# Mixture of experts in the order of their loads, with small units for the light experts

## The edit

The experts run in the order of their loads, which VectorE counts and ranks; a rank's expert number is written to BUSY, and the DMA queue's engine reads it before it fetches the weights. There are still 19 units in a layer, now in eight groups that are gathered together. In a tuple (rank, place, size, offset), size 2 is a unit with 128 slots in three passes and size 1 one with 64 slots: the high parts of its tokens fill 64 columns of the stationary matrix and the low parts the other 64, two passes (by the high and the low weights) form all four products, and the halves of the result are added afterwards by ScalarE and VectorE. Ranks 0 to 6 have 128 slots, ranks 7 to 15 have 64. The units with offset 128 (the tokens beyond 128 of ranks 0, 1 and 2) run in fp32 on the ring's slots, with no split of their weights. Casts and subtractions of a layer's weights do not begin ahead of that layer's ranks.

```diff
-NU = NE + 3
+GROUPS = [[(0, 0, 2, 0), (0, 2, 2, 128)], [(7, 0, 1, 0), (3, 2, 2, 0), (8, 1, 1, 0)],
+          [(1, 0, 2, 0), (1, 2, 2, 128)], [(9, 0, 1, 0), (4, 2, 2, 0), (10, 1, 1, 0)],
+          [(2, 0, 2, 0), (2, 2, 2, 128)], [(11, 0, 1, 0), (5, 2, 2, 0), (12, 1, 1, 0)],
+          [(13, 0, 1, 0), (6, 2, 2, 0), (14, 1, 1, 0)], [(15, 0, 1, 0)]]
+UNITS = [(g, *unit) for g, members in enumerate(GROUPS) for unit in members]
+NU = len(UNITS)
+FIRST = [sum(len(m) for m in GROUPS[:g]) for g in range(len(GROUPS) + 1)]
+def pieces(g):
+    if len(GROUPS[g]) == 2:
+        return [(0, 2 * P, 2), (2 * P, 4 * P, 2)]
+    if len(GROUPS[g]) == 3:
+        return [(0, 2 * P, 1), (2 * P, 4 * P, 2)]
+    return [(0, P, 1)]
+def gather_turns(u):
+    g = UNITS[u + 1][0] + 1 if u + 1 < NU else len(GROUPS)
+    if g == len(GROUPS):
+        return None, [], False
+    n, i = len(GROUPS[g - 1]), u + 1 - FIRST[g - 1]
+    return g, range(KD * i // n // 2 * 2, KD * (i + 1) // n // 2 * 2), i == n - 1
...
+            n = KD * 4 * P
+            v.XS = [a.take(KD, 4 * P, at=n * i, whole=ARENA_R) for i in range(2)]
+            v.XW = [a.take(KD, 4 * P, at=n * i) for i in range(2)]
+            v.mem = a.take(TT, D, at=n)
+            a.at = 2 * n
             v.HR = a.take2(TT, D)
-            v.SIL = [a.take(FE) for _ in range(2)]
+            v.SIL = [RT[:, FE * i:FE * (i + 1)] for i in range(2)]
+            v.HID32 = a.take(4, P, at=a.at)
+            v.HIDS = a.take(4, 2, 64, at=a.at, whole=ARENA_R)
...
+        def copies(layer, g, k, copy):
+            for a, b, n in pieces(g):
+                src = banks[bank_of("moe", layer, "in", g, k)][:, a:b].rearrange("p (a i s) -> p i a s", i=2, s=64)
+                dst = MO.XS[g % 2][:, k, a:b].rearrange("p (i a s) -> p i a s", i=2, s=64)
+                if n == 1:
+                    src, dst = banks[bank_of("moe", layer, "in", g, k)][:, a:b], MO.XS[g % 2][:, k, a:b]
+                copy(dst, src)
...
+                if u["rank"]:
+                    layer, o = u["rank"]
+                    if (layer, o) not in numbers:
+                        sp.wait_ge(vector.sem, vector.at("moe", layer, "ranked"))
+                        numbers[layer, o] = eng.value_load(BUSY[0:1, o:o + 1], min_val=0, max_val=NE - 1)
+                    src = u["pick"](numbers[layer, o])
...
-                def gather(p, ks):
-                    n = min(2, NU - 2 * p) * P
+                def gather(g, ks):
                     for k in ks:
-                        b = next_bank(*key, "in", p, k)
-                        pe.wait_ge(vector.sem, vector.at(*key, "one_hot", p))
+                        b = next_bank(*key, "in", g, k)
+                        pe.wait_ge(vector.sem, vector.at(*key, "one_hot", g))
+                        o = banks[b][:, :].rearrange("p (a i s) -> p i a s", a=4, i=2)
                         for i, part in enumerate((MO.HR.hi, MO.HR.lo)):
                             for t in range(TT):
-                                last = eng.matmul(banks[b][:, i * T:i * T + n], part[:, t, k * P:(k + 1) * P],
-                                                  MO.S[:, t, 0:n], start=t == 0, stop=t == TT - 1)
-                        last.then_inc(sums.sem, sums.up(*key, "in", p, k))
-                        frees(b, vector if k % 2 else scalar, *key, "in", p, k)
+                                last = eng.matmul(o[:, i, :, :], part[:, t, k * P:(k + 1) * P],
+                                                  MO.S[:, t, :], start=t == 0, stop=t == TT - 1)
+                        last.then_inc(sums.sem, sums.up(*key, "in", g, k))
+                        frees(b, vector if k % 2 else scalar, *key, "in", g, k)
+                def slot_weights(g):
...
-                    if u < NE:
-                        return take((*key, name, u, j), pick(u))
-                    return take((*key, name, u, j), pick(0), spill=(layer, u - NE), pick=pick)
+                    return take((*key, name, u, j), pick(0), split=not beyond, rank=(layer, r), pick=pick)
+                def mm_small(o, hi_lo, w, start, stop):
+                    eng.matmul(o, hi_lo, w.hi, start=start, stop=False)
+                    return eng.matmul(o, hi_lo, w.lo, start=False, stop=stop)
                 def up(name, u):
+                    g, r, at, n, beyond = UNITS[u]
                     b = next_bank(*key, name, u)
-                    pe.wait_ge(scalar.sem, scalar.at(*key, "in", u // 2, KD - 2))
-                    pe.wait_ge(vector.sem, vector.at(*key, "in", u // 2, KD - 1))
+                    pe.wait_ge(scalar.sem, scalar.at(*key, "in", g, KD - 2))
+                    pe.wait_ge(vector.sem, vector.at(*key, "whole", g) if beyond else
+                               vector.at(*key, "in", g, KD - 1))
                     for j in range(2):
                         w = weights(name, u, j)
                         for k in range(4):
-                            last = mm(banks[b][:, :], MO.XS[u % 3][:, 4 * j + k, :], w[:, k, :],
-                                      j == 0 and k == 0, j == 1 and k == 3)
+                            c, first, end = 4 * j + k, j == 0 and k == 0, j == 1 and k == 3
+                            if beyond:
+                                last = mm(banks[b][:, :], MO.XW[g % 2][:, c, P * at:P * at + P], w[:, k, :], first,
+                                          end)
+                            elif n == 1:
+                                x = MO.XS[g % 2][:, c, P * at:P * at + P]
+                                last = mm_small(banks[b][:, :], x, w[:, k, :], first, end)
+                            else:
+                                x = MO.XS[g % 2][:, c, P * at:P * at + 2 * P]
+                                last = mm(banks[b][:, :], Split(x[:, 0:P], x[:, P:2 * P]), w[:, k, :], first, end)
...
+                                if beyond:
+                                    last = mm(banks[b][:, :], MO.HID32[:, c, :], wk, first, end)
+                                elif n == 1:
+                                    x = MO.HIDS[:, c, :, :]
+                                    last = mm_small(banks[b][:, :], x.rearrange("p i s -> p (i s)"), wk, first, end)
+                                else:
+                                    last = mm(banks[b][:, :], MO.HID[:, c, :], wk, first, end)
...
+                    g, ks, last_turn = gather_turns(u)
+                    gather(g, ks)
                     if u >= 0:
                         down(u)
-                    if 2 * p < NU and u % 2 == 0:
-                        for n in range(2 * p, min(2 * p + 2, NU)):
-                            places(n)
+                    if last_turn:
+                        slot_weights(g)
+                    if u + 1 < NU:
+                        places(u + 1)
...
-                    if u["m"] is not None and u["m"] >= m_top:
+                    if u["m"] is not None and u["m"] >= m_top or u["rank"] and u["rank"][0] > ranked[0]:
...
+                        o, sil = banks[bank_of(*key, "gate", u + 1)], MO.SIL[(u + 1) % 2][0:n, :]
                         sc.wait_ge(sums.sem, sums.at(*key, "gate", u + 1))
+                        if u >= 0:
+                            sc.wait_ge(vector.sem, vector.at(*key, "up", u))
                         if u >= 1:
                             sc.wait_ge(sums.sem, sums.at(*key, "turned", u - 1))
-                        act(MO.SIL[(u + 1) % 2], banks[bank_of(*key, "gate", u + 1)][:, :], ACT.Silu,
-                            *key, "gate", u + 1)
+                        if n == P:
+                            act(sil, o[:, :], ACT.Silu, *key, "gate", u + 1)
+                        else:
+                            copy(sil, o[64:P, :], *key, "gate_low", u + 1)
...
+                            copy(MO.HID32, turned, *key, "hid_high", u)
+                        elif n == 1:
+                            copy(MO.HIDS[:, :, 0, :], turned, *key, "hid_high", u)
+                        else:
+                            split_high(MO.HID, turned, *key, "hid_high", u)
...
+                        if n_up == 64:
+                            sc.wait_ge(vector.sem, vector.at(*key, "gate", u + 1))
+                            act(sil, sil, ACT.Silu, *key, "gate", u + 1)
...
+                            sc.wait_ge(sums.sem, sums.at(*key, "up", u + 1))
+                            copy(MO.SIL[u % 2][0:64, :], banks[bank_of(*key, "up", u + 1)][64:P, :],
+                                 *key, "up_low", u + 1)
...
+                stt(load, at[:, 2 * NE:3 * NE], 32.0, const("prio16"), ALU.mult, ALU.add)
+                tt(square, inner(load), outer(load), ALU.is_ge)
+                reduce(MO.rank, square, ALU.add)
+                tt(by_rank, inner(MO.rank), outer(const("place")[:, 0:NE]), ALU.is_equal)
+                tt(square, by_rank, inner(const("prio16")), ALU.mult)
+                reduce(MO.busy, square, ALU.add)
```

(81 more changed lines are left out.)

171 lines of the change are left out of this document (92 added, 79 removed).

## The program it belongs to

```python
def moe_ffn(h, w_router, b_router, w_gate, w_up, w_down):
    x2 = h.reshape(T, D)                       # T = 256, D = 1024
    idx, wts = route(x2, w_router, b_router)   # two of 16 experts for each token
    ...
    def expert_block(args):
        xb, e = args
        return (jax.nn.silu(xb @ w_gate[e]) * (xb @ w_up[e])) @ w_down[e]
    ys = lax.map(expert_block, (xs, block_expert)).reshape(cap, D)
    y = jnp.zeros((T, D), h.dtype).at[buf_tok].add(ys * buf_w[:, None].astype(ys.dtype))
    return y.reshape(B, S, D)
```

## Baseline

| | |
|---|---|
| time, median of three (lowest to highest) | 3599.46 us (3598.83 to 3600.45) |
| profiled execution: its time, its span | 3597.93 us, 3596.2 us |
| TensorE busy, share of the span | 86% |
| VectorE busy | 60% |
| ScalarE busy | 41% |
| the weights' subtractions on VectorE (L1863), all stages | 1017.7 us in 448 |
| the weights' casts on ScalarE (L1340), all stages | 847.0 us in 448 |
| first gather to last scatter of both expert layers, from the trace | 487.7 to 1775.2 us, with the attention layer in between |
| memory traffic, mean; the fastest of 40 slices of the span | 170 GB/s; 286 GB/s |
| granted TensorE clock, mean | 0.924 |

### Profiler output for the unedited kernel

The page is one execution under the profiler, slowest core; times in us unless marked ns, Lnnn a source line. Parts: engine busy times, 40 slices in busy tenths (PEclk is TensorE's granted clock), DMA queues, the critical chain, the costliest instruction groups (busy, mean ns, idle before and its releaser), DMA issues.

```text
span 3596.2 us, 41278 instructions
## 1 busy us (share of the span) xinstructions
PE 3075.1 (86%) x16752; PEld 2614.9 (73%) x16752; DVE 2157.5 (60%) x2906; ACT 1477.0 (41%) x1701; POOL 133.7 (4%) x175
## 2 busy tenths in 40 slices
PE   7888989999867778989779998899946779997998
PEld 6666577777756667777668987788933368996897
DVE  2233177767763467777755664546669934665565
ACT  0111045555522255665535555545520024553454
POOL 1000000000000000000000000000015400000000
PEclk9999989999978889999989998899967889998999
DMA  8443457767742347767543553235520233553352
GB/s 278 152 138 120 152 190 286 269 249 282 256 152 95 124 180 263 258 245 264 199 141 129 188 174 125 82 129 168 184 71 30 64 135 106 186 178 129 123 188 106
DMA packets 373486, 610.24 MB, mean 170 GB/s; under 512 B 9616, under 2 KB 232864, under 8 KB 373168
## 3 DMA queue, kind: packets, MB, share of 16 engines
q1 hardware_dynamic: 367328, 585.14, 47.4%
q0 software_dynamic: 5968, 22.46, 1.8%
HBM read 606.51 MB, written 1.05 MB: 169 GB/s over the span
## 4 chain that ended last, share of the span: by engine, by line
PE 70%; DVE 16%; issue 6%; ACT 6%; DMA 1%; POOL 0%; DVEq 0%; ACTq 0%; POOLq 0%
PE bank L506 16%; PE bank L509 15%; PE bank L508 15%; PE bank L507 15%; DVE ARENA L1876 5%; PE bank L579 4%; DVE ARENA L1888 3%; ACT parts L1340 2%; PE bank L787 2%; PE bank L858 2%; DVE parts L1863 2%; ACT ARENA L1348 2%; DVE ARENA_R L1888 2%; PE bank L514 1%; DVE X L1888 1%
## 5 line engine op out<-in xcount | busy, mean ns | idle before, releaser
L1863 DVE TENSOR_TENSOR parts<-ring,parts 128x2048 fp32r<-128x2048 f32 x448 | 1017.7, 2287 | 477.8 <-ACT parts L1340 477.7
L1340 ACT CAST parts<-ring 128x2048 fp32r<-128x2048 f32 x448 | 847.0, 1901 | 412.8 <-PE bank L508 388.4
L506 PE MATMUL bank<-parts,ARENA_R 128*128 128x512 f32 x1616 | 647.2, 401 | 96.4 <-issue 66.0
L506 PE MATMUL bank<-ARENA_R,parts 128*128 128x256 f32 x2112 | 610.3, 289 | 57.8 <-DVE ARENA_R L1888 24.8
L507 PE MATMUL bank<-parts,ARENA_R 128*128 128x512 f32 x1616 | 636.3, 394 | 0.0
L508 PE MATMUL bank<-parts,ARENA_R 128*128 128x512 f32 x1616 | 635.7, 393 | 0.0
L507 PE MATMUL bank<-ARENA_R,parts 128*128 128x256 f32 x2112 | 607.2, 288 | 0.0
L508 PE MATMUL bank<-ARENA_R,parts 128*128 128x256 f32 x2112 | 606.8, 287 | 0.0
L506 PEld LDWEIGHTS bank<-ARENA_R,parts 128*128 128x128 f32 x2112 | 415.3, 197 | 65.3 <-DVE ARENA_R L1888 27.6
L506 PEld LDWEIGHTS bank<-parts,ARENA_R 128*128 128x128 f32 x1616 | 307.3, 190 | 174.6 <-issue 83.1
L507 PEld LDWEIGHTS bank<-ARENA_R,parts 128*128 128x128 f32 x2112 | 415.5, 197 | 1.3
(11 more groups left out here) (160 smaller groups left out, 2940.1 us busy)
## 6 DMA issues: line engine op xcount, KB each, us to landing
ring<-in_ffn_w_up SPq DMA_DIRECT2D x88, 1024.0 KB, 5.1
ring<-in_moe_w_gate SPq DMA_DIRECT2D x76, 1024.0 KB, 6.1
ring<-in_moe_w_up SPq DMA_DIRECT2D x76, 1024.0 KB, 7.0
ring<-in_moe_w_down SPq DMA_DIRECT2D x76, 1024.0 KB, 5.0
ring<-in_w_ada SPq DMA_DIRECT2D x56, 1024.0 KB, 5.3
ring<-in_ffn_w_down SPq DMA_DIRECT2D x44, 1024.0 KB, 4.9
ring<-in_xa_wkv SPq DMA_DIRECT2D x32, 1024.0 KB, 5.7
ring<-in_a_w_in SPq DMA_DIRECT2D x16, 1024.0 KB, 5.6
```

The costliest lines, as they stand in the source:

```text
L506: eng.matmul(o, l.hi, r.hi, start=start, stop=False)
L1340: eng.copy(p[:, 0, 0:size], w).then_inc(hi.sem, 1)
L1863: eng.tensor_tensor(p[:, 1, 0:size], w, p[:, 0, 0:size].bitcast(F32), ALU.subtract) \
```

## On the chip

Change in run time: +0.44%.

The changed kernel takes 3614.82 us (median of five, 3613.82 to 3617.88) against 3599.55 us (3598.83 to 3600.86) for the kernel before: a ratio of 1.0044, 95% interval 1.0029 to 1.0058, that is slower by 0.44%. Forecast were 3567 us.

A forecast was written before the change was run, and what follows sets the result against it. TensorE was taken to set the pace, with VectorE close behind. From 3599.5 us, 52 less for two expert layers and 20 more for waiting on ranks gave about 3567 us, 8 in 10 between 3525 and 3606.

The forecast's parts named there:

- 52 us shorter: Both expert layers: 449 us in place of 475 for a layer, so 52 us less for two.
- a transfer limit: Small units: 6.3 MB of weights at 290 GB/s are 22 us, a little over the rate the stretch shows.
- TensorE sets the pace of the expert layers: Second expert layer: TensorE busy 90%, VectorE 76%, 257 GB/s arriving; TensorE sets the pace, VectorE close behind.
- its work falls by 42 us in each: TensorE per layer: 49 us less for 64-slot units, 15 more for fp32 units, some 8 less for fewer gathers.
- the price of a unit beyond 128: Units beyond 128 slots: fp32 products take TensorE 21.2 us, VectorE is spared all splits; a unit rises from 25 to 28.
- The small unit's 21.5 us: 64-slot units: from 25 to about 21.5 us, not 19, given VectorE's 20 us and transfers of 22 us.
- The 20 us for ranks that must be known before weights are fetched: Head of each layer: first product near 499 to 500 instead of 495.2, then an empty ring; 10 us a layer.
- The way to the other side: Small units stay at 24 us, beyond units and empty ring cost in full: about 3620 us; chance of slower 0.15.

## Looking back

### Why the prediction was wrong

3567 us and faster were forecast, 3614.8 us and slower by 0.44% were measured.

The main cause is the order of work in ScalarE's queue, with VectorE's behind it. ScalarE casts weights ahead of their use; the loop that decides how far stops after three slots that are split. The new fp32 units have slots that aren't split, so it stepped over them and put the cast of weights whose transfer was still on its way in front of copies for which TensorE was waiting. In the first expert layer that made three waits of up to 7.1 us before fp32 products (20.7 us), and two of 5.1 and 5.2 us before others. With nothing but a stop to this run-ahead, on both engines, at the weights of the unit in hand, the kernel took 3550.1 us: 65 us less than the changed kernel's 3614.8, and 46 us less than the kernel before in the same session (3596.05), a ratio of 0.9875. With the fp32 units put back to three passes, which takes away the slots that are stepped over, it took 3567.0 us.

Point by point:

- The two expert layers together were forecast 52 us shorter and came 5 us longer (465.0 and 415.5 us for 448.0 and 427.9). With the run-ahead stopped they were 50 us shorter (427.8 and 397.8). That this meets the 52 is partly luck. The forecast had 84 us less work and gave 32 of it back to VectorE and a transfer limit; measured were 90 us less work, of which 6 us came back as idle time and 33 as slow products.
- That TensorE sets the pace of the expert layers and that its work falls by 42 us in each (49 for two passes in place of three, 8 for fewer gathers, less 15 for fp32) was right. Reckoned at full clock with one set of distances, it fell by 45.4 and 42.8 us; with the wider spacing of 512-column products in the changed kernel (0.233 us for 0.228), by 41 and 38.
- The step that failed is the price of a unit beyond 128, put at a rise from 25 to 28 us, and of the small units beside it: for both it put waits between engines at nothing. The forecast said that such a unit "spares VectorE all its splits" and didn't ask what unsplit slots do to the loop that paces the splits, though the loop stood in the code. In the two layers 43 us of idle time and 50 us of slow products (some 35 us of it the lower clock) came, and ate the 88 us of work.
- The clock was left out of the sum altogether. The granted clock of the two layers fell from 0.99 and 0.97 to 0.93 and 0.93. After a wait of 5.16 us the products started 0.43 us apart for over 5 us and not 0.23, so such a wait cost about 8 us. With the run-ahead stopped the slow time fell from 61 to 44 us in the two layers, with no edit that touches TensorE's products; by the clock records alone, from 51 to 32 us, where the kernel before had 16.
- The small unit's 21.5 us came from a limit of 290 GB/s, and over short stretches there is no such limit: the turn of the changed kernel in the window below, from one scatter to the next, took 19.7 us at 338 GB/s. It is a mixed turn (24 products of a big unit's up weights, 16 of a small unit's down and 16 of the next small unit's gate weights) and still holds waits of 0.5 and 1.4 us for VectorE's subtractions, so it isn't the price of a small unit. Over whole layers no kernel drew more than 283 GB/s. Undoing the small units in the kernel with the stop made it 67 us slower (3617.6 us), close to the 63 us that nine units at 3.5 us in two layers had been put at, but by other terms: 116 us of work, less 49 us mainly of waits and slow products that such units bring.
- The 20 us for ranks that must be known before weights are fetched came near in size and by another cause. The first expert product of layer 0 started at 499.8 us, as forecast (499 to 500), and the first scatters came 13.9 and 5.2 us later, 19.1 in all. But with the weights of fixed experts, fetched and split ahead, the kernel took 3613.4 us, no less: from the gather to the first scatter it saved 7.5 us, and the gather itself began later, with three of VectorE's 2.3 us subtractions now standing in the router's chain. 7.4 us of the 13.9 went with the stopped run-ahead. Of the rest, some 3 us are an estimate for the second unit's 16 gate and up products in fp32 (0.88 us each for 0.68 in three passes), and 3 us are open.
- The way to the other side that was named, small units held by their longer chain and a transfer limit, was not the way it came; that its 3620 us is close to the measured 3614.8 is chance. With the run-ahead stopped and that chain put first in the queues the kernel took 3569.9 us, 20 us more than with the stop alone.

The window of the mixed turn in the changed kernel, and one of the same length in the kernel before (us, busy PE, PEld, DVE, ACT, POOL, PEclk, DMA share, GB/s):

```profile
1407.10:1426.80 19.70, 17.76 (x81) 13.77 (x80) 15.62 (x13) 13.83 (x13) 0.00 (x0) 1.00 0.94 338
...
839.00:858.70 19.70, 17.72 (x88) 14.82 (x87) 13.11 (x16) 11.43 (x11) 0.00 (x0) 1.00 0.98 369
```

Of the slow 44 us that remain with the run-ahead stopped, some stand behind pairs of waits after a small unit (2.2 us at its gather, up to 2.3 us before the next products); with the small units undone they were 14 us. No run took one wait of a pair away by itself, so how much hangs on the pairs is open.

### What to carry to other kernels

Where an engine prepares data ahead for another, the limit of its run-ahead is part of the critical path: a new kind of item that the limit doesn't count lets it run into a transfer that hasn't landed, in front of work that somebody waits for. When a change takes work off the busiest engine, sum its waits at each new place as well, and price a wait of several us as wait plus slow clock. A prefetch can be free to give up, if its preparation was taking time from a serial chain. Before a kind of wait is blamed for slow clock, look in both kernels how often such a wait was followed by it.

### What the runs showed of the hardware that was not expected

- One wait of 5.16 us brought TensorE to half its clock for over 5 us of products; two waits of 2.2 and 2.3 us with 0.74 us of work between them did so for over 3 us (products 0.43 us apart), and so did each of the eight such pairs in the changed kernel's two layers. Single waits of up to 2.0 us did it now and then: 8 of 32 in the kernel before, each for some 3 us (one at 686.51 us, after a wait of 1.98 us). What tells these 8 from the other 24 is open.
- Slices of 90 us hide what the transfers reach: the fastest of 40 slices of the kernel before had shown 286 GB/s, a stretch of 19.7 us in the same trace 369 GB/s (839.0 to 858.7 us). Over a whole expert layer the most was 283 GB/s, in the kernel with the run-ahead stopped.
- Products of 512 columns at full clock stood 0.228 us apart on average in the expert layers of the kernel before and 0.233 us in those of the changed kernel, for the same form of product; why is open.
- 16 loads of a register from SBUF on the queue of the transfers, in each of two layers, had no cost that shows in the sum: 3613.4 us without them and 3614.8 with, though the weights were also fetched and split earlier in the kernel without.
- An fp32 unit with 13 us more work for TensorE in a layer than one in three passes made the kernel 17 us faster (3550.1 for 3567.0 us), with 26 us less idle time of TensorE in the two layers. It spares the other two engines six splits a unit; that this is the reason is likely and not tested.
